# Gate table of a PEER layer: gated one-hot rows of every second group move to GpSimd, ungated rows are shared anew between VectorE and ScalarE

## What was changed

GpSimd makes the gated rows of slots 1 and 3, with the same operation that VectorE used; VectorE keeps those of slots 0 and 2. Ungated rows of slots 0, 1 and 2 are VectorE's, those of slot 3 ScalarE's, in one call at the end of a run for the next run. `gated` now counts three groups a run, `matched` one, and `pool_gated` two; TensorE waits for GpSimd's rows at slots 1 and 3. GpSimd's multiply of the early activations (`weigh`) is put between its row work, two runs later than the stage that it reads.

```diff
--- before.py
+++ after.py
@@ -1942,7 +1942,7 @@
         turned, turned_out = sem("turned"), sem("turned_out")
         gated = sem("gated")
         banks_done, banks_out = sem("banks_done"), sem("banks_out")
-        apart, matched, weighed = sem("apart"), sem("matched"), sem("weighed")
+        apart, matched, weighed, pool_gated = sem("apart"), sem("matched"), sem("weighed"), sem("pool_gated")
         minus = place("table_minus", [P, TD], F32, 206)
         gaps = place("table_gaps", [P, 2, SLOT_TOKENS, NK], F32, 194)
         u_bank = [each[:, :].rearrange("p (b t) -> p b t", b=TB) for each in shared]
@@ -1965,13 +1965,30 @@
                 sp.wait_ge(banks_out, emptied((q + 1) * RUNS_OF_PART - 1, SLOTS - 1))
                 sp.dma_start(table[q], stages[q % 2][:]).then_inc(stored[q % 2], 16)
 
+        def gate_rows(eng, run, s):
+
+            start = run * RUN + s * SLOT_TOKENS
+            for j in range(SLOT_TOKENS):
+                last = eng.tensor_scalar(hot[:, s, 1, j, :], cst["iota"][:, :],
+                                         picksT[:, 1, start + j:start + j + 1],
+                                         picksT[:, 2, start + j:start + j + 1], ALU.is_equal, ALU.mult)
+            return last
+
         @block.gpsimd
         def _(pool):
-            for q in range(PARTS):
+            def weigh(q):
                 pool.wait_ge(banks_out, emptied((q + 1) * RUNS_OF_PART - 1, SLOTS - 1))
                 acts = early[:, :, q * PART:(q + 1) * PART]
-                last = pool.tensor_tensor(acts, acts, stages[q % 2][:, 0:EARLY, :], ALU.mult)
-                last.then_inc(weighed, 1)
+                pool.tensor_tensor(acts, acts, stages[q % 2][:, 0:EARLY, :], ALU.mult).then_inc(weighed, 1)
+
+            pool.wait_ge(turned_out, 3)
+            for run in range(RUNS):
+                for s in range(1, SLOTS, 2):
+                    pool.wait_ge(banks_done, run * SLOTS + (s + 1))
+                    gate_rows(pool, run, s).then_inc(pool_gated, 1)
+                if run >= 3 and run % RUNS_OF_PART == 1:
+                    weigh((run - 3) // RUNS_OF_PART)
+            weigh(PARTS - 1)
 
         @block.tensor
         def _(pe):
@@ -2007,9 +2024,12 @@
             per_slot = 3 * DC * LATER // (RUNS * SLOTS)
             for run in range(RUNS):
                 for s in range(SLOTS):
-                    pe.wait_ge(gated, run * SLOTS + (s + 1))
+                    if s < SLOTS - 1:
+                        pe.wait_ge(gated, run * (SLOTS - 1) + (s + 1))
+                    else:
+                        pe.wait_ge(matched, run + 1)
                     if s % 2:
-                        pe.wait_ge(matched, run * (SLOTS // 2) + (s // 2 + 1))
+                        pe.wait_ge(pool_gated, run * (SLOTS // 2) + (s // 2 + 1))
                     pe.wait_ge(banks_out, run * SLOTS + (s + 1))
                     for j in range(SLOT_TOKENS):
                         last = pe.matmul(banks[s][:, j, :], hot[:, s, 1, j, :], hot[:, s, 0, j, :],
@@ -2035,20 +2055,16 @@
                 stream.split_low(dve, *early_step(*divmod(2 * EARLY + n, 2)))
 
             for run in range(RUNS):
-                for s in range(SLOTS):
+                for s in range(SLOTS - 1):
                     dve.wait_ge(banks_done, run * SLOTS + (s + 1))
                     start = run * RUN + s * SLOT_TOKENS
+                    rows_done = dve.tensor_tensor(hot[:, s, 0],
+                                                  cst["iota"][:, :].unsqueeze(1).to_broadcast([P, SLOT_TOKENS, NK]),
+                                                  picksT[:, 0, start:start + SLOT_TOKENS].unsqueeze(2)
+                                                  .to_broadcast([P, SLOT_TOKENS, NK]), ALU.is_equal)
                     if s % 2 == 0:
-                        dve.tensor_tensor(hot[:, s, 0],
-                                          cst["iota"][:, :].unsqueeze(1).to_broadcast([P, SLOT_TOKENS, NK]),
-                                          picksT[:, 0, start:start + SLOT_TOKENS].unsqueeze(2)
-                                          .to_broadcast([P, SLOT_TOKENS, NK]), ALU.is_equal)
-                    for j in range(SLOT_TOKENS):
-                        gated_hot = dve.tensor_scalar(hot[:, s, 1, j, :], cst["iota"][:, :],
-                                                      picksT[:, 1, start + j:start + j + 1],
-                                                      picksT[:, 2, start + j:start + j + 1],
-                                                      ALU.is_equal, ALU.mult)
-                    gated_hot.then_inc(gated, 1)
+                        rows_done = gate_rows(dve, run, s)
+                    rows_done.then_inc(gated, 1)
                     if run == 0 and s == 1:
                         low_half(1)
                 if (run + 2) % RUNS_OF_HALF == 0 and 2 <= (run + 2) // RUNS_OF_HALF < HALF_KEYS:
@@ -2058,23 +2074,22 @@
         def _(act):
             act.sem_inc(banks_out, SLOTS)
 
-            def match(run, s):
-
-                gap = gaps[:, s // 2]
+            def match(run):
+
+                gap = gaps[:, run % 2]
                 for j in range(SLOT_TOKENS):
-                    at = run * RUN + s * SLOT_TOKENS + j
+                    at = run * RUN + (SLOTS - 1) * SLOT_TOKENS + j
                     last = act.activation(gap[:, j, :], cst["iota"][:, :], ACT.Square, bias=minus[:, at:at + 1])
                 last.then_inc(apart, 1)
-                act.wait_ge(apart, run * (SLOTS // 2) + (s // 2 + 2))
-                act.activation(hot[:, s, 0], gap[:, :, :], ACT.Relu, bias=1.0, scale=-1.0)\
+                act.wait_ge(apart, run + 2)
+                act.activation(hot[:, SLOTS - 1, 0], gap[:, :, :], ACT.Relu, bias=1.0, scale=-1.0)\
                     .then_inc(matched, 1)
 
             def high_half(n):
                 stream.split_high(act, *early_step(*divmod(2 * EARLY + n, 2)))
 
             act.wait_ge(apart, 1)
-            for s in range(1, SLOTS, 2):
-                match(0, s)
+            match(0)
             high_half(1)
             for run in range(RUNS):
                 q, in_part = divmod(run, RUNS_OF_PART)
@@ -2086,8 +2101,8 @@
                     at = in_part * RUN + s * SLOT_TOKENS
                     act.copy(stages[q % 2][:, :, at:at + SLOT_TOKENS],
                              banks[s][:, :, :].rearrange("p t i -> p i t")).then_inc(banks_out, 1)
-                    if s % 2 and run + 1 < RUNS:
-                        match(run + 1, s)
+                if run + 1 < RUNS:
+                    match(run + 1)
                 if run % RUNS_OF_HALF == 0 and 2 <= run // RUNS_OF_HALF + 1 < HALF_KEYS:
                     high_half(run // RUNS_OF_HALF + 1)
```

## The program it belongs to

```python
PEER_HEADS, PEER_NKEYS, PEER_TOPK = 8, 128, 16
eidx = jnp.take_along_axis(cidx, top_pos, axis=-1)     # s1i * 128 + s2i
gates = jax.nn.softmax(top_s, axis=-1)
...
a = jnp.einsum('td,ted->te', xs, u[es])
hact = (jax.nn.gelu(a.astype(jnp.float32)) * gs).astype(xs.dtype)
return jnp.einsum('te,ted->td', hact, v[es])
```

## Where the time went without the edit

| | before |
|---|---|
| median of 3 runs | 3364.81 us (3364.76 to 3366.1) |
| span of the profiled execution | 3364.3 us |
| TensorE (PE) busy, whole span | 3295.5 us, 98% |
| VectorE (DVE) busy | 2190.3 us, 65% |
| ScalarE (ACT) busy | 1153.1 us, 34% |
| GpSimd (POOL) busy | 1199.9 us, 36% |

### One profiled run, no edit

How to read it: one execution, slowest core, us unless ns; L and a number is a source line. 1 busy time by engine, 2 the same in 40 slices (tenths; PEclk the granted TensorE clock), 3 DMA queues, 4 the chain that set the end, 5 groups by cost and what they waited for, 6 DMA issues and landing times.

```text
span 3364.3 us, 49504 instructions
## 1 busy us (share of the span) xinstructions
PE 3295.5 (98%) x16957; PEld 2898.0 (86%) x16957; DVE 2190.3 (65%) x3869; ACT 1153.1 (34%) x1789; POOL 1199.9 (36%) x917
## 2 busy tenths in 40 slices
PE   8999999999999999999999999999999999999999
PEld 6778877878788887899989998998999899989988
DVE  2003413881158898887777788777777777777776
ACT  3122223652232497333333333333222322222321
POOL 3344432454445500044434344332333333333332
PEclk9999999999999999999999999999999999999999
DMA  4233330004322345488888888888888888878886
GB/s 152 82 88 94 98 90 26 26 26 143 107 101 88 113 188 197 148 303 289 304 299 306 287 309 289 297 289 263 268 266 267 262 273 267 265 263 270 266 262 233
DMA packets 369235, 686.55 MB, mean 204 GB/s; under 512 B 212816, under 2 KB 213200, under 8 KB 365904
## 3 DMA queue, kind: packets, MB, share of 16 engines
q1 hardware_dynamic: 295264, 415.74, 38.6%
q0 software_dynamic: 73872, 269.52, 22.7%
HBM read 654.76 MB, written 30.41 MB: 204 GB/s over the span
## 4 chain that ended last, share of the span: by engine, by line
PE 61%; DVE 0%; issue 0%
PE shared L2314 10%; PE shared L2312 10%; PE shared L2313 10%; PE exp_o L2336 7%; PE exp_o L2338 7%; PE exp_o L2334 7%; PE shared L2338 3%; PE shared L2334 3%; PE shared L2336 3%; PE exp_o L241 0%; DVE h L2462 0%
## 5 line engine op out<-in xcount | busy, mean ns | idle before, releaser
L2314 PE MATMUL shared<-x_high,exp_ul 128*128 128x384 f32 x1920 | 642.5, 335 | 0.0
L2312 PE MATMUL shared<-x_high,exp_uh 128*128 128x384 f32 x1920 | 642.4, 335 | 0.0
L2313 PE MATMUL shared<-x_low,exp_uh 128*128 128x384 f32 x1920 | 642.3, 335 | 0.0
L2292 POOL DMA_INDIRECT exp_rows<-in_v_rows,exp_now x256 | 331.2, 1294 | 707.0 <-DVE h L2453 655.5
L2292 POOL DMA_INDIRECT exp_rows<-in_u_rows,exp_now x256 | 317.4, 1240 | 514.6 <-DVE exp_rows L2446 455.2
L2372 ACT CAST exp_vh<-exp_raw 128x1024 fp32r<-128x1024 f32 x252 | 255.9, 1051 | 444.3 <-PE exp_o L2338 235.2
L2334 PE MATMUL exp_o<-exp_vh,exp_ah 128*128 128x512 f32 x1024 | 399.0, 390 | 1.3 <-issue 1.3
L2338 PE MATMUL exp_o<-exp_vh,exp_al 128*128 128x512 f32 x1024 | 399.4, 390 | 0.0
L2336 PE MATMUL exp_o<-exp_vl,exp_ah 128*128 128x512 f32 x1024 | 399.4, 390 | 0.0
L2432 DVE TENSOR_TENSOR exp_vl<-exp_raw,exp_vh 128x1024 fp32r<-128x1024 f32 x256 | 304.8, 1222 | 133.0 <-ACT exp_vh L2372 132.5
L2312 PEld LDWEIGHTS shared<-x_high,exp_uh 128*128 128x128 f32 x1920 | 360.6, 188 | 1.2
(11 more groups left out here) (397 smaller groups left out, 6205.3 us busy)
## 6 DMA issues: line engine op xcount, KB each, us to landing
exp_raw<-in_v SPq DMA_DIRECT2D x256, 512.0 KB, 4.6
exp_raw<-in_u SPq DMA_DIRECT2D x240, 512.0 KB, 5.8
w_in_raw<-in_w_in SPq DMA_DIRECT2D x88, 512.0 KB, 3.6
gate_table<-table_stage SPq DMA_DIRECT2D x12, 2048.0 KB, 6.6
exp_gates<-gate_table SPq DMA_DIRECT2D x124, 192.0 KB, 6.4
w_out_raw<-in_w_out SPq DMA_DIRECT2D x32, 512.0 KB, 3.7
w_q_raw<-in_w_q SPq DMA_DIRECT2D x32, 512.0 KB, 3.7
w_q_raw<-in_u SPq DMA_DIRECT2D x16, 512.0 KB, 3.7
```

The lines of the kernel that those rows point to most:

```text
L2292: pool.indirect_dma_start(rows[slot][:, :], None, sparse["v" if kind == "mix" else "u"], bass.IndirectOffsetOnAxis(ap=now[:, turn, place_n ...
L2312: pe.matmul(bank, uh[:, b, c, :], xh[:, 0:DENSE_TB, c, :], start=(c == 0), stop=False)
L2313: pe.matmul(bank, uh[:, b, c, :], xl[:, 0:DENSE_TB, c, :], start=False, stop=False)
L2314: last = pe.matmul(bank, ul[:, b, c, :], xh[:, 0:DENSE_TB, c, :], start=False, stop=(c == DC - 1))
```

## On the chip

The kernel now needs 1.4% more time.

The changed kernel takes 3412.43 us (median of 4 runs, 3410.84 to 3413.0) against 3364.78 us before: ratio 1.0136, 95% interval 1.0124 to 1.0148. It is 47.65 us slower.

A forecast was written before the change was run, and what follows sets the result against it. TensorE, VectorE and GpSimd were all to end near 5.3 to 5.4 us a run instead of 5.8; some 0.45 us saved in about 21 runs gave 3364.8 - 9.5, about 3355 us, range 3346 to 3386.

The forecast's parts named there:

- The step that failed: Gate-table stage: a 128-column GpSimd row takes 0.2 to 0.4 us, 3 us a run, from a 640-column cast of 716 ns.
- the forecast's 2: Gate-table stage: GpSimd, waiting out three VectorE compares, goes from 3 us to about 5 us a run.
- The rival that was named: Gate-table stage: GpSimd row 0.6 us plus waiting out compares, 6.8 us a run, kernel near 3388 us; slower overall 0.25.
- TensorE's floor: Gate-table stage: 40 TensorE records a run take 5.2 to 5.3 us; as the only limit, the saving is 13 us.

## Afterwards

### Why the kernel became slower and the forecast of 3355 us was wrong

**The main cause.** GpSimd's price for a gated row of 128 columns. The change gives it 192 of them, and in the changed kernel one takes 971 ns in the mean: 184.1 us of work in a stage that took 143.3 us before. GpSimd is busy 18.00 of 18 us in the stage, the stage's matmuls take 188.1 us, and the kernel goes from 3364.8 to 3412.4 us. In 45 of the 48 groups that GpSimd makes, TensorE's weight loads start 0.07 us after GpSimd's last row ends. With half of these rows given back to VectorE the kernel took 3364.15 us, as before the change; with all of them given back it took 3373.97 us.

**How much is its own price, and how much is company.** With VectorE making no rows a GpSimd row still took 786 ns in the median, GpSimd was still busy without a pause, and the kernel took 3381.5 us, 16 us more than before. Beside VectorE's row work the mean rose from 828 to 971 ns and the time to 3412.4 us: the other 31 us of the loss. GpSimd has no pause in either kernel, so the time follows its work: 192 x 143 ns are 27.5 of the 31 us. That kernel had some contention left, so even of its 16 us a part is company: its mean lies 42 ns above its median, and over 192 rows that is 8 us. By this estimate the price alone costs about 8 us and contention the rest. The price alone still makes the change lose, as 192 x 0.786 = 151 us is more than the whole stage took before.

The rows of the changed kernel show with whom they contend. Of its 192 rows 49 met no VectorE operation and took 784 to 792 ns. The 97 that met a compare of VectorE for the ungated rows, which has two SBUF inputs, and nothing longer, took 1032 ns in the mean. The 14 that met VectorE's making of a low half of the products' weights, with two SBUF inputs again and 1.23 us long, took 1466 ns in the mean. The 32 that met only VectorE's gated rows took 850 ns in the mean. The mechanism shows in single operations: with VectorE idle a row took 0.79 us; one that met two VectorE operations with two SBUF inputs took 1.95 us and ended 0.58 us after them. The Trainium skill, SBUF — State Buffer, "Who interferes with whom", states that a VectorE instruction with two SBUF inputs contends with a GpSimd instruction that reads SBUF; the trace agrees, 1.95 against 0.79 us.

**The step that failed.** The forecast took 0.2 to 0.4 us for a GpSimd row, from a cast of 640 columns that took 716 ns. Scaling that by columns assumed that nearly all of its time depends on the width. Here, with VectorE making no rows, a full row started every 0.77 us and one of half the width took 0.65 us to the next start: about 0.53 us of it is there whatever the width, an estimate from these two widths. The cast also has one step and no scalars; a single compare took 0.57 us to the next start, 0.20 less than compare and multiply. Eight rows a run were put at 3 us, and at 5 us with VectorE's compares waited out. Alone they take 8 x 0.786 = 6.3 us, in company 7.8. The wait, 1.5 us a run against the forecast's 2, was sized about right; the price of the row was not. The Trainium skill, GPSIMD Engine Reference, "Engine selection", holds GpSimd for roughly line rate with one input. At 128 columns this operation isn't near it, with one start in 0.77 us against one in 0.26 us on VectorE, and the measurement decides.

**The rival that was named.** The forecast's way to a slower kernel was a row of 0.6 us that also waits out VectorE's compares, 6.8 us a run and 3388 us. That was the mechanism, mis-sized: the row itself takes 0.79 us, and a run 7.8 us. The range, which ended at 3386 us, left this out.

**What else was off.** The forecast charged VectorE 0.14 us for each of eight operations beside GpSimd, 1.1 us a run. A compare took 0.72 us in the mean instead of 0.68, and a gated row followed another after 0.28 instead of 0.26 us: together 0.2 to 0.3 us a run. And it read the last 17 us of the stage before the change as one where ScalarE makes no more rows; there it is busy 16.52 of 17 us, and its last rows start at 1303.6 us.

**What held.** VectorE and ScalarE set the pace before and were relieved: in the same 18 us they fell from 17.73 and 17.81 us busy to 9.81 and 9.89. A part of that is the slower pace; per run of 16 tokens both fell from 5.7 to 4.3 us. TensorE's floor of 5.2 to 5.3 us a run was nearly right: where GpSimd had cheaper operations and VectorE no rows, it ran at 5.2 us a run, 4.9 in its fastest stretch, and the kernel took 3349.5 us. The stage's time passed to the end in full: 44.7 us in the stage, 44.7 us in the span. VectorE's sum by rows, made for the kernel with all gated rows on it, was right as well: a run took 6.3 us, and the kernel 3373.97 us where 3375 was expected.

**What stays open.** With one group a run on GpSimd the kernel only equalled the one before, although ScalarE was relieved there and VectorE's sum was 5.3 us a run. VectorE was busy 16.46 of 18 us, with 122 TensorE records in them, 5.9 us a run. GpSimd was a part of it: in 15 of 24 runs TensorE's weight loads of the slot with GpSimd's rows started 0.07 us after the last of them. How the rest divides between VectorE's rows and its waits, no run takes apart. Nor does a run show why rows that met only VectorE's gated rows took 850 ns and not 786.

### What to carry to other kernels

Before work goes to GpSimd, look for the price of the same operation at the same width in a trace, and without one, measure it. Of the 0.77 us of a 128-column row here about 0.53 didn't depend on the width, and a long operation of another kind scaled by its columns can be low by half or more. Multiply by the count and compare with the stage: here 192 x 0.786 = 151 us against a stage of 143 us settles it before any contention is counted. Then add what VectorE's two-input operations do to it, and don't look for GpSimd among the releasers: its hold on TensorE appeared as "issue", and what gave it away was its own busy share of 100% and TensorE's weight loads, which started 0.07 us after its last row.

### What the runs showed of the hardware that was not expected

- A compare and multiply with two per-partition scalars on GpSimd, float32, VectorE quiet: 786 ns for 128 columns and 583 ns for 64; from start to start 0.77 and 0.65 us. On VectorE the same operation of 128 columns follows the one before it after 0.26 us.
- On GpSimd a multiply of two 128-column tensors (454 ns; 0.44 us to the next start) is cheaper than a compare of one tensor with a per-partition scalar (599 ns; 0.57 us), though it reads twice as much.
- GpSimd's gated rows wait out VectorE's operations with two SBUF inputs: 1.95 us in place of 0.79 under 1.23 + 0.69 us of them. With VectorE making no rows, each of the nine rows above 0.9 us had such an operation beside it.
